# Gathered expert rows in four-rank, 32-token columns, multiplied in two column groups of TensorE

## The chip, the cores and the metric

The kernel runs on one core of a Trainium2 chip. The metric is the device time of one execution in microseconds. Before the change three runs took 4003.78, 4009.28 and 4017.06 us, so the median is 4009.28 us.

## The reference

Two transformer blocks run one after the other on 256 tokens of width 1024, in fp32. The part that the change touches is the expert layer of the first block, run for the main tokens and the context tokens of layer 0 and for the main tokens of layer 1. Each token picks 128 of 16384 experts (8 heads, 16 ranks each). An expert is one row of a table `peer_down` and one of a table `peer_up`, 1024 numbers each:

```python
q = (h @ w_pq).reshape(B, L, PEER_HEADS, 2, PEER_QDIM // 2)
s = jnp.einsum("blhpd,hpkd->blhpk", q, peer_keys)
sv, si = lax.top_k(s, PEER_TOPK)
...
eidx = jnp.take_along_axis(cidx, pos, axis=-1)
gate = jax.nn.softmax(top_s, axis=-1)
...
a = jnp.einsum("tkd,td->tk", peer_down[ee], hh)
act = (gg * jax.nn.gelu(a)).astype(hh.dtype)
return jnp.einsum("tk,tkd->td", act, peer_up[ee])
```

Around it stand latent attention, a Fourier branch, a pooling branch and gates; the second block (feed-forward, convolution, block attention) follows.

## The kernel before, in words

**Stages.** The program is written by hand, engine by engine, from one list of stages. It begins with the modulation products (`mod`) and the first token mixing. Then come three runs of the expert layer, named x0 (main tokens, layer 0), c0 (context tokens, layer 0) and x1 (main tokens, layer 1). A run handles its 256 tokens in two gathers of 128 tokens. This gives six gathers, numbered `G` = 0 to 5 (`GATHERS`, line 46): G 0 and 1 are x0, 2 and 3 are c0, 4 and 5 are x1.

**One gather.** It has 16 groups of 8 ranks. For a rank, GpSimd issues one indirect DMA that brings, for each of the 128 tokens, one table row of 4 KB into one of eight buffers `rows[:, j, :]`, token on its own partition. In the runs x0 and c0 all eight buffers serve the down rows of group n, then the up rows of group n-1, then the down rows of group n+1, and so on (`down`, `up` and `pair` of the GpSimd block, lines 2665 to 2699). A down row may be fetched once the up row two groups back in its buffer is used (`upp_done`). An up row may be fetched once the down row in its buffer is used (`down_done`).

**Down rows (VectorE).** Each is multiplied by the token's vector and summed (line 2072), giving `a8`; a gelu in small steps with one tanh on ScalarE and the gate follow, giving `act8` (lines 2078 to 2093).

**Up rows (TensorE, VectorE).** ScalarE makes a 128x128 diagonal matrix from each column of `act8` (`diags`, line 1552). TensorE multiplies each diagonal with the row buffer in two halves of 512 columns, accumulating in two PSUM banks, `UPB` and `UPB + 1`, over all 128 ranks (`up`, line 1037). In the gathers of `SPLIT` (G 1 and 3), TensorE does only the upper half and VectorE adds the lower one, one instruction per row (`low`, line 2105).

**What sets the order around it.** Between groups each engine runs pieces of other work, placed by hand in two slots per group (`beside_a`, `beside_b`): queries and ranking of the same run, and attention, gates and projections of the next one. On TensorE a group is: pieces of the first slot, `up(n - 1)`, pieces of the second slot. On VectorE it is: `down(n)`, first pieces, `low(n - 1)` in the split gathers, `act_of(n)`, second pieces. On ScalarE it is: `diags(n - 1)`, first pieces, `tanh(n)`, second pieces. The ranking (`route`, line 1962) writes the expert numbers into `idx[t]`. GpSimd copies eight columns at a time into small offset tiles before it issues (`offsets`, line 2659). While a run gathers, TensorE's other products rotate over four PSUM banks (`ROT_GATHER`). Weights of the other pieces come through the SP queue.

The run x1 uses other functions (`by_turns`) and is not changed. The functions, with their line numbers:

Of the kernel before, what the change touches and what calls it, by code (L numbers as in the profile page):

```python
# [13 lines left out]
P = 128  # L14
D = 1024
KT = D // P
TOK = 256
TT = TOK // P
# [31 lines left out]
SPLIT = (1, 3)  # L50
# [322 lines left out]
def build(nc, A, out):  # L373
# [19 lines left out]
    with ctx:  # L393
# [20 lines left out]
        iota = sb("iota", [P, TOP])  # L414
        cvec = sb("cvec", [P, KT, 2])
# [12 lines left out]
        diag = sb("diag", [P, DIAGS, P])  # L428
        nmax, rsum, rinv = (sb(n, [P, 8]) for n in ("nmax", "rsum", "rinv"))
# [115 lines left out]
        ROT_GATHER = [0, 1, 2, 3]  # L545
        ROT2, WIDE = [0, 1, 2, 3], [4, 5, 6, 7]
# [20 lines left out]
        low_done = sem("low_done")  # L567
# [51 lines left out]
        def low_wait(eng, G, g, n):  # L619

            if G in SPLIT:
                eng.wait_ge(low_done, 8 * g + (P * SPLIT.index(G) + n))

# [21 lines left out]
        def _(pe):  # L645
# [4 lines left out]

            def job(key):
                b = banks[0][rot[0] % len(banks[0])]
                rot[0] += 1
# [32 lines left out]
            def start():  # L686
                pe.wait_ge(ld_const, 16 * 6)
# [174 lines left out]
            def att(run, i):  # L862
# [19 lines left out]
                if i >= 2:  # L882
# [3 lines left out]
                    if hh % 2 == 0:  # L886
                        job(("pv", run, hh // 2))
                    pv = ps[:, job_bank["pv", run, hh // 2], :]
# [5 lines left out]
                    if hh % 2:  # L894
                        mm_at["pv", run, hh // 2] = count[0]
                if 1 <= i <= H:
# [90 lines left out]
            def take(run):  # L987
                for b in TAKEN:
                    taken_at[run, b] = uses[b]
                    uses[b] += 1  # L990
                banks[0] = ROT_GATHER

# [37 lines left out]
            def gather(run, t, n0, n1, beside_a, beside_b):  # L1030
# [5 lines left out]

                def up(g, first=False, last=False, G=G):
# [11 lines left out]
                run_stages(beside_a)  # L1049
                if n0 <= 1 < n1 and G in (0, 4):  # L1050
                    taken(pe, run, TAKEN[0:2])
                def group(n):
                    if not is_group(n, 0):
                        up(n - 1, first=is_group(n, 1))
                    elif G in JOINED:
                        up(GROUPS - 1, last=True, G=G - 1)

                groups(pe, n0, n1, group)
                run_stages(beside_b)
                if n1 == GROUPS and G + 1 not in JOINED:  # L1060
                    up(GROUPS - 1, last=True)
# [284 lines left out]
        def _(act):  # L1346
# [14 lines left out]
            def start():  # L1361
                act.wait_ge(ld_const, 16 * 6)
                act.activation(cth[:, :, :], cvec[:, :, :], ACT.Tanh, scale=0.5).then_inc(silu_t, 1)
# [185 lines left out]
            def gather(run, t, n0, n1, beside_a, beside_b):  # L1549
                G = GATHER_NO[run, t]  # L1550

                def diags(g):
                    act.wait_ge(act_ready, g + (GROUPS * G + 1))
# [194 lines left out]
        def _(dve):  # L1748
# [36 lines left out]
            def start():  # L1785
                dve.wait_ge(ld_const, 16 * 6)
# [174 lines left out]

            def route(run, t, k, part_):
# [34 lines left out]
                v(dve.tensor_scalar(idx[t][:, cols], ia[:, cols], float(l * KEYS * KEYS), None, ALU.add))  # L1997
                at_mark(dve, "tope", run, no)
# [58 lines left out]
            def gather(run, t, n0, n1, beside_a, beside_b):  # L2057
# [26 lines left out]
                def act_of(g, first=False):  # L2084
# [4 lines left out]
                    dve.wait_ge(gelu_step, 3 * g + (base + 3))  # L2089
                    if G or not first:  # L2090
                        dve.wait_ge(diag_ready, 8 * g + P * G)
                    gt = gates[t][:, 0:GROUP] if first else gates[t][:, bass.ds(g * GROUP, GROUP)]
                    dve.tensor_tensor(act8[:, :], g1[:, :], gt, ALU.mult).then_inc(act_ready, 1)  # L2093
                    dve.wait_ge(act_ready, g + (GROUPS * G + 1))

                def low_last():

                    base = P * SPLIT.index(G)
                    for j in range(GROUP):
                        dve.wait_ge(row_in[j], 512 * (G + 1))  # L2100
                        dve.wait_ge(low_done, 8 * (GROUPS - 1) + base + j)
                        dve.scalar_tensor_tensor(ps[:, UPB + 1, :], rows[:, j, 512:D], act8[:, j:j + 1], ps[:, UPB + 1, :],
                                                 ALU.mult, ALU.add).then_inc(low_done, 1)

                def low(g, first=False, G=G):

                    low_sum = ps[:, UPB + 1, :]
                    base = P * SPLIT.index(G)
                    for j in range(GROUP):
                        dve.wait_ge(row_in[j], 32 * g + 16 * (32 * G + 3))  # L2110
                        row, weight = rows[:, j, 512:D], act8[:, j:j + 1]
                        if first and j == 0:
                            dve.tensor_scalar(low_sum, row, weight, None, ALU.mult).then_inc(low_done, 1)
                            continue
                        dve.wait_ge(low_done, 8 * g + (base + j))
                        dve.scalar_tensor_tensor(low_sum, row, weight, low_sum, ALU.mult, ALU.add).then_inc(low_done, 1)  # L2116

                def group(n, stages_a=(), stages_b=()):
# [3 lines left out]
                    if first and G - 1 in SPLIT:  # L2122
                        low(GROUPS - 1, G=G - 1)
# [4 lines left out]
                    if G in SPLIT and G + 1 not in JOINED and is_group(n, GROUPS - 1):  # L2128
                        low_last()
# [6 lines left out]
            def sum_of(run, t):  # L2136
# [5 lines left out]
                low_wait(dve, G, 0, P)  # L2142
                dve.tensor_tensor(mb[:, :], up_sum, mb[:, :], ALU.mult).then_inc(sum_read, 1)
# [7 lines left out]
            def fin(run, t):  # L2151
# [16 lines left out]
                if run != "x0" and t == TT - 1:  # L2168
                    for b in TAKEN:
# [258 lines left out]
        def _(sp):  # L2428
            for dst, src in ((cvec[:, :, :], A["cvec"]), (ident[:, :], A["ident"]), (sel[:, :, :], A["sel"]), (rope[:, :, :], A["rope"]),
                             (iota[:, :], A["iota"]), (vecs[:, :], A["vecs"])):  # L2430
# [133 lines left out]
        def _(pool):  # L2564
# [81 lines left out]
            def gather(run, t):  # L2646
# [34 lines left out]
                def up(g, par, last=False, ahead=None, G=G):  # L2681
                    for j in range(GROUP):
                        if last:
                            pool.wait_ge(upp_done, 8 * g + (P * G - GROUP + j + 1))
                            low_wait(pool, G, g, j + 1 - GROUP)
# [8 lines left out]
                def pair(m, until=True, ranked=None):  # L2694
                    down(m * 2, 0, ahead=(iup[1], m * 2 - 1))
                    up(m * 2 - 1, 1, ahead=(idown[1], m * 2 + 1))
                    down(m * 2 + 1, 1, ahead=(iup[0], m * 2))
# [3 lines left out]
                if G in JOINED:  # L2701
                    down(0, 0, (iup[1], GROUPS - 1, idx[GATHERS[G - 1][1]]))
# [3 lines left out]
                down(1, 1, (iup[0], 0))  # L2706
# [13 lines left out]
                if G + 1 not in JOINED:  # L2720
                    offsets(iup[1], GROUPS - 1)
# [112 lines left out]
```

## Time and profile before

| | |
|---|---|
| median of three runs | 4009.28 us |
| lowest, highest run | 4003.78 us, 4017.06 us |
| the profiled execution, first to last instruction (its span) | 4008.0 us |
| TensorE matmul busy | 3299.1 us, 82% |
| VectorE busy | 2521.1 us, 63% |
| ScalarE busy | 936.0 us, 23% |
| GpSimd busy | 1513.9 us, 38% |
| HBM read | 1153.47 MB, 288 GB/s over the span |

For the profiled execution the span is the only time listed; it lies 1.3 us under the median of the runs.

A view by windows gives, for each stretch of time, the busy time of each engine, the granted share of TensorE's clock (1.0 is 2.4 GHz, 0.5 is 1.2 GHz), the busy share of the 16 DMA engines and what they moved per second. A view by source line gives durations (shortest, median, longest). A view of waits says what an engine's idle time ended on. The timeline gives start and duration of instructions in order.

### The profile page before, as it was taken

To read this page: it belongs to the slowest core of one execution; us is meant where nothing else is said; L and a number is where in the kernel's file an instruction comes from. 1 tells how busy PE (TensorE), PEld (TensorE's weight loads), DVE (VectorE), ACT (ScalarE), POOL (GpSimd) and SP (SyncE) were. 2 spreads that over 40 slices of the span, in tenths; PEclk is the share of its full clock that TensorE was granted. 3 is DMA by queue.
4 is the path that set the end of the run, shared out by engine and by line. 5 is a ranking of instruction groups with operands and counts; after the bars stand their busy time and mean duration, and the time that the engine had idled before them with its cause. 6 is when DMAs were issued, how large, how long until landed. Compare 5 with 4: busy or idle time off the path is not lost. (4 is left out here: it accounts for less than half of the span.)

```text
span 4008.0 us, 42773 instructions
## 1 busy us (share of the span) xinstructions
PE 3299.1 (82%) x13606; PEld 2096.9 (52%) x13606; DVE 2521.1 (63%) x5326; ACT 936.0 (23%) x1946; POOL 1513.9 (38%) x1757
## 2 busy tenths in 40 slices
PE   6999987887784897866678777777789979999999
PEld 2475643344361453333346322222289869797798
DVE  2313789457788787677743776666555766565564
ACT  1301211121111111211131111111133633334433
POOL 0000566555565666666600667677700000000000
PEclk7999998998896898987899999999999989999999
DMA  6575999999998999999915999999945315454444
GB/s 265 196 265 209 368 399 360 350 348 369 341 400 327 361 398 368 372 400 406 405 44 186 353 374 395 370 393 388 381 172 190 127 69 188 172 192 172 155 159 157
DMA packets 274031, 1156.77 MB, mean 289 GB/s; under 512 B 30913, under 2 KB 31681, under 8 KB 235458
## 3 DMA queue, kind: packets, MB, share of 16 engines
q0 software_dynamic: 221184, 805.40, 52.4%
q1 hardware_dynamic: 52674, 349.23, 23.6%
q8 instruction: 87, 1.43, 0.1%
q14 instruction: 86, 0.70, 0.0%
HBM read 1153.47 MB, written 1.05 MB: 288 GB/s over the span
## 5 line engine op out<-in xcount | busy, mean ns | idle before, releaser
L1045 PE MATMUL ps<-rows,diag 128*128 128x512 f32 x1536 | 804.1, 673 | 337.2 <-DMA rows<-in_peer_up,iup 324.6
L2072 DVE CUSTOM_DVE_ANT_0 rows<-rows,ps 128x1024 f32<-128x1024 f32 x512 | 610.1, 1219 | 215.3 <-DMA rows<-in_peer_down,idown 191.1
L1045 PEld LDWEIGHTS ps<-rows,diag 128*128 128x128 f32 x1536 | 309.4, 212 | 807.3 <-DMA rows<-in_peer_up,iup 515.4
L1005 PE MATMUL ps<-rows,diag 128*128 128x512 f32 x1024 | 511.3, 624 | 182.2 <-DMA rows<-in_peer_up,iup 175.0
L2656 POOL DMA_INDIRECT rows<-in_peer_down,idown x512 | 488.7, 954 | 364.1 <-PE ps L1045 186.2
L2656 POOL DMA_INDIRECT rows<-in_peer_up,iup x512 | 484.8, 947 | 241.6 <-DVE a L2072 137.1
L1097 PE MATMUL ps<-hT_hi,w_hi 128*128 128x256 f32 x1600 | 453.9, 284 | 8.9 <-DVE hT_lo L2230 8.9
L1099 PE MATMUL ps<-hT_lo,w_hi 128*128 128x256 f32 x1600 | 455.3, 285 | 0.0
L1098 PE MATMUL ps<-hT_hi,w_lo 128*128 128x256 f32 x1600 | 452.9, 283 | 0.0
L1005 PEld LDWEIGHTS ps<-rows,diag 128*128 128x128 f32 x1024 | 176.0, 191 | 516.1 <-DMA rows<-in_peer_up,iup 385.4
L2016 DVE CUSTOM_DVE_ANT_0 rows<-rows,ps 128x1024 f32<-128x1024 f32 x256 | 308.2, 1220 | 210.4 <-DMA rows<-in_peer_down,idown 207.8
L2731 POOL TENSOR_TENSOR ss<-nwt,minus_half 128x1 f32<-128x1 f32 x24 | 13.2, 551 | 1078.6 <-DVE nwt L1776 1078.6
L2220 DVE TENSOR_TENSOR w_lo<-wring,w_hi 128x2048 fp32r<-128x2048 f32 x120 | 274.7, 2291 | 115.2 <-ACT w_hi L1619 113.4
L1558 ACT ACTIVATE diag<-ident,act 128x128 f32<-128x128 f32 x768 | 245.0, 391 | 427.4 <-DVE act L2093 267.7
L1097 PEld LDWEIGHTS ps<-hT_hi,w_hi 128*128 128x128 f32 x1600 | 307.1, 192 | 11.0 <-issue 10.9
L1098 PEld LDWEIGHTS ps<-hT_hi,w_lo 128*128 128x128 f32 x1600 | 306.1, 191 | 0.1
L1099 PEld LDWEIGHTS ps<-hT_lo,w_hi 128*128 128x128 f32 x1600 | 305.0, 191 | 0.0
L2574 POOL DMA_INDIRECT rows<-in_peer_down,idown x256 | 243.0, 949 | 127.7 <-issue 62.8
L2574 POOL DMA_INDIRECT rows<-in_peer_up,iup x256 | 246.2, 962 | 99.8 <-issue 69.7
L1619 ACT ACTIVATE w_hi<-wring 128x2048 fp32r<-128x2048 f32 x120 | 229.2, 1911 | 116.7 <-DMA wring<-in_wdn 86.0
L2116 DVE SCALAR_TENSOR_TENSOR ps<-rows,act,ps 128x512 f32<-128x512 f32 x246 | 185.7, 755 | 88.0 <-DMA rows<-in_peer_up,iup 74.8
L1562 ACT ACTIVATE th<-g 128x8 f32<-128x8 f32 x96 | 19.9, 208 | 844.6 <-DVE g L2026 540.1
(325 smaller groups left out, 4523.9 us busy)
## 6 DMA issues: line engine op xcount, KB each, us to landing
wring<-in_wgu SPq DMA_DIRECT2D x66, 1024.0 KB, 4.8
wring<-in_wdn SPq DMA_DIRECT2D x33, 1024.0 KB, 4.7
wring<-in_wG SPq DMA_DIRECT2D x29, 1024.0 KB, 8.0
rows<-in_wmod SPq DMA_DIRECT2D x27, 1024.0 KB, 8.1
wring<-in_wpq SPq DMA_DIRECT2D x24, 1024.0 KB, 6.9
rows<-in_wgu SPq DMA_DIRECT2D x22, 1024.0 KB, 4.7
wring<-in_wmod SPq DMA_DIRECT2D x21, 1024.0 KB, 7.2
rows<-in_peer_down,idown POOLq DMA_INDIRECT x768, 6.4
```

The lines of the kernel that those rows point to most:

```text
L1005: ins = pe.matmul(ps[:, UPB + half, :], diag[:, j % DIAGS, :], rows[:, s, half * 512:(half + 1) * 512], start=(first and j == 0), stop=(la ...
L1045: ins = pe.matmul(ps[:, UPB + half, :], diag[:, j % DIAGS, :], rows[:, j, half * 512:(half + 1) * 512], start=(first and j == 0), stop=(la ...
L1097: pe.matmul(out_, lh[l_at], rh[r_at], start=start, stop=False, skip_group_check=skip)
L1098: pe.matmul(out_, ll[l_at], rh[r_at], start=False, stop=False, skip_group_check=skip)
L1099: return pe.matmul(out_, lh[l_at], rl[r_at], start=False, stop=stop, skip_group_check=skip)
L1558: act.activation(diag[:, j % DIAGS, :], ident[:, :], ACT.Copy, scale=act8[:, j:j + 1]).then_inc(diag_ready, 1)
L1619: act.activation(W2_HI[c % SLOTS2], W2[c % SLOTS2], ACT.Copy).then_inc(hi_ready, 1)
L2016: dve.tensor_tensor_reduce(out=rows[:, s, :], in0=rows[:, s, :], in1=h_ps, scale=1.0, scalar=0.0, op0=ALU.mult, op1=ALU.add, accum_out=a8[ ...
L2072: dve.tensor_tensor_reduce(out=rows[:, j, :], in0=rows[:, j, :], in1=h_ps, scale=1.0, scalar=0.0, op0=ALU.mult, op1=ALU.add, accum_out=a8[ ...
L2220: dve.tensor_tensor(W2_LO[c % SLOTS2], w, W2_HI[c % SLOTS2].bitcast(f32), ALU.subtract).then_inc(lo_ready, 1)
L2574: pool.indirect_dma_start(out=rows[:, s, :], out_offset=None, in_=table, in_offset=bass.IndirectOffsetOnAxis(ap=offs, axis=0)).then_inc(ro ...
L2656: pool.indirect_dma_start(out=rows[:, j, :], out_offset=None, in_=table, in_offset=bass.IndirectOffsetOnAxis(ap=offs[:, j:j + 1], axis=0)) ...
```

## The change

In the first two runs an up gather no longer brings one rank for 128 tokens. The numbers are rearranged so that buffer column 4s + j holds, on partition 32i + m, rank 4s + i of token 32j + m. So one gather brings four ranks for 32 tokens. It moves the same bytes. The product for one buffer has a 128x32 weight matrix: the four ranks' weights on four stacked diagonals. Its two halves of 512 columns go to two different column groups of the array, j and j + 2 (modulo 4), and write 32 partitions each. TensorE does both halves in all four gathers; `low` and `SPLIT` are gone.

For this, `act8` has to be moved across partitions. VectorE spreads it into a masked 128x32 tile, TensorE multiplies it in four small products with a constant (`move`) into PSUM bank 3, and ScalarE copies the result out and makes eight 128x32 weights. `move(n - 1)` stands ahead of the first slot's pieces on TensorE. Bank 3 leaves the rotation of the other products while x0 and c0 gather. VectorE writes the rearranged numbers, 16 small instructions for each set of ranked heads.

```diff
             def take(run):
-                for b in TAKEN:
+                for b in TAKEN if run == "x1" else [MOVE] + TAKEN:
...
+                def move(g, G=G):
+                    pe.wait_ge(act_ready, g + (GROUPS * G + 1))
+                    for i in range(QUADS):
+                        ins = pe.matmul(ps[QUAD * i:QUAD * (i + 1), MOVE, 0:GROUP], quad_id, act_masked[:, GROUP * i:GROUP * (i + 1)],
+                                        start=True, stop=True, tile_position=(0, QUAD * i), skip_group_check=True)
+                    ins.then_inc(act_sent, 1)
...
-                        for half in range(1 if G in SPLIT else 2):
-                            ins = pe.matmul(ps[:, UPB + half, :], diag[:, j % DIAGS, :], rows[:, j, half * 512:(half + 1) * 512],
-                                            start=(first and j == 0), stop=(last and j == GROUP - 1), skip_group_check=True)
+                        for half in range(2):
+                            qd = QUAD * ((j + 2 * half) % QUADS)
+                            ins = pe.matmul(ps[qd:qd + QUAD, UPB + half, :], quad_w[:, j, :], rows[:, j, half * 512:(half + 1) * 512],
+                                            start=(first and j < QUADS), stop=(last and j >= GROUP - QUADS), tile_position=(0, qd), skip_group_check=True)
                         ins.then_inc(upp_done, 1)
...
+                def group(n, stages_a=()):
                     if not is_group(n, 0):
+                        move(n - 1)
+                        run_stages(stages_a)
                         up(n - 1, first=is_group(n, 1))
...
+                def quad_weights(g):
+                    act.wait_ge(act_sent, g + (GROUPS * G + 1))
+                    act.activation(act_moved[:, :], ps[:, MOVE, 0:GROUP], ACT.Copy).then_inc(act_copied, 1)
+                    act.wait_ge(act_copied, g + (GROUPS * G + 1))
+                    for j in range(GROUP):
+                        if not (G == 0 and is_group(g, 0)):
+                            act.wait_ge(upp_done, 8 * g + (P * G - GROUP + j + 1))
+                        act.activation(quad_w[:, j, :], quad_id, ACT.Copy, scale=act_moved[:, j:j + 1]).then_inc(diag_ready, 1)
...
+            def moved_rows(t, of, l, cols):
+                for i in range(QUADS):
+                    for j in range(QUADS):
+                        src = of[QUAD * j:QUAD * (j + 1), cols].rearrange("p (s i) -> p s i", i=QUADS)[:, :, i]
+                        dst = idx_moved[t][QUAD * i:QUAD * (i + 1), cols].rearrange("p (s j) -> p s j", j=QUADS)[:, :, j]
+                        dve.tensor_scalar(dst, src, float(l * KEYS * KEYS), None, ALU.add)
...
                     if G or not first:
-                        dve.wait_ge(diag_ready, 8 * g + P * G)
...
+                        dve.wait_ge(act_sent, g + GROUPS * G)
+                    dve.tensor_tensor(masked, sent, mask, ALU.mult).then_inc(act_ready, 1)
...
-                    if not first and G in SPLIT:
-                        low(n - 1, is_group(n, 1))
...
-                            if isinstance(g, int) and g < 2:
-                                low_wait(pool, G - 1, g, P - 2 * GROUP + j + 1)
-                            else:
-                                low_wait(pool, G, g, j + 1 - 2 * GROUP)
...
-                down(1, 1, (iup[0], 0))
+                down(1, 1, (iup[0], 0, idx_moved[t]))
```

The sum at a gather's end becomes three VectorE instructions instead of one, because the lower half lies 64 partitions away. SP loads one more small constant (`quad`) ahead of the first weights.

TensorE, first groups of G 0, before. `diag` is the weight, `rows` the buffers; `hT` products are a piece beside the gather.

```order
L978 MATMUL ps<-keysT,shared 128x128 x8
L732 MATMUL ps<-ident,h_ctx 128x128 x16
L914 MATMUL ps<-hT,wring 128x256 x16
L1045 MATMUL ps<-rows,diag 128x512 x16
L914 MATMUL ps<-hT,wring 128x256 x16
L1045 MATMUL ps<-rows,diag 128x512 x16
L914 MATMUL ps<-hT,wring 128x256 x16
```

The same place in the changed kernel (`act_masked` and `quad` are the inputs of `move`):

```order
L988 MATMUL ps<-keysT,shared 128x128 x8
L1051 MATMUL ps<-act_masked,quad 32x8 x4
L740 MATMUL ps<-ident,h_ctx 128x128 x16
L924 MATMUL ps<-hT,wring 128x256 x16
L1064 MATMUL ps<-rows,diag 32x512 x16
L1051 MATMUL ps<-act_masked,quad 32x8 x4
L924 MATMUL ps<-hT,wring 128x256 x16
L1064 MATMUL ps<-rows,diag 32x512 x16
```

Four small products are new ahead of each group's other pieces, and the sixteen up products of a group have 32 columns instead of 128.

VectorE, a group of G 1 after its eight down rows, before. L2078 to L2093 are the gelu and the gate, L1888 to L1901 a piece of attention.

```order
L2078 TENSOR_TENSOR g<-a 128x8
L2080 TENSOR_SCALAR g<-g 128x8
L2082 TENSOR_TENSOR g<-g,a 128x8
L1888 TENSOR_REDUCE nmax<-ps 128x2
L1899 RECIPROCAL rinv<-rsum 128x1
L1901 TENSOR_SCALAR shared<-shared,rinv 128x256
L1899 RECIPROCAL rinv<-rsum 128x1
L1901 TENSOR_SCALAR shared<-shared,rinv 128x256
L2116 SCALAR_TENSOR_TENSOR ps<-rows,act,ps 128x512 x8
L2088 SCALAR_TENSOR_TENSOR g<-th,a 128x8
L2093 TENSOR_TENSOR act<-g,gates 128x8
```

The same group in the changed kernel:

```order
L2130 TENSOR_TENSOR g<-a 128x8
L2132 TENSOR_SCALAR g<-g 128x8
L2134 TENSOR_TENSOR g<-g,a 128x8
L1930 TENSOR_REDUCE nmax<-ps 128x2
L1941 RECIPROCAL rinv<-rsum 128x1
L1943 TENSOR_SCALAR shared<-shared,rinv 128x256
L1941 RECIPROCAL rinv<-rsum 128x1
L1943 TENSOR_SCALAR shared<-shared,rinv 128x256
L2140 SCALAR_TENSOR_TENSOR g<-th,a 128x8
L2143 TENSOR_TENSOR act<-g,gates 128x8
L2150 TENSOR_TENSOR act_masked<-act,quad 128x32
```

The eight instructions on the lower half are gone, and one small masked product stands behind the gate.

## Rows read from the trace of the kernel before

**Rows 1.** Windows of G 0 to 3: PE, PEld, DVE, ACT, POOL, clock, DMA share, GB/s
```profile
395.00:450.00 55.00, 51.49 (x258) 44.84 (x257) 37.37 (x112) 12.01 (x29) 23.63 (x28) 0.97 0.89 346
450.00:650.00 200.00, 180.95 (x528) 100.14 (x527) 164.38 (x457) 32.48 (x91) 130.59 (x149) 0.97 0.99 385
650.00:720.00 70.00, 43.64 (x87) 18.36 (x86) 63.94 (x186) 9.70 (x30) 45.06 (x52) 0.80 0.91 330
720.00:855.00 135.00, 122.47 (x359) 64.36 (x358) 57.38 (x124) 27.39 (x80) 74.48 (x87) 0.96 0.92 348
855.00:1080.00 225.00, 174.79 (x466) 83.67 (x464) 168.97 (x319) 37.55 (x121) 126.24 (x147) 0.89 0.94 354
1080.00:1236.00 156.00, 118.01 (x418) 76.44 (x416) 129.45 (x311) 25.85 (x74) 93.14 (x109) 0.87 1.00 391
1236.00:1337.00 101.00, 52.73 (x115) 22.15 (x115) 86.63 (x221) 17.82 (x50) 62.33 (x72) 0.71 0.88 319
1337.00:1540.00 203.00, 182.09 (x507) 96.74 (x505) 154.18 (x410) 29.48 (x95) 133.47 (x153) 0.97 1.00 392
1540.00:1660.00 120.00, 92.21 (x204) 39.67 (x205) 69.70 (x170) 22.49 (x66) 77.44 (x88) 0.86 0.94 352
1660.00:2014.00 354.00, 243.09 (x615) 118.63 (x613) 268.42 (x483) 55.52 (x172) 234.34 (x271) 0.83 1.00 398
```

**Rows 2.** DMA view of 1660 to 2000 us: GB/s in 40 slices, and the mean
```profile
GB/s 410 406 409 411 369 387 416 411 411 412 408 410 361 342 411 410 407 410 410 412 411 409 413 402 368 414 410 409 410 407 413 412 409 411 375 384 412 411 406 410
DMA packets 36578, 136.98 MB, mean 403 GB/s; under 512 B 4063, under 2 KB 4191, under 8 KB 35794
```

**Rows 3.** Waits of GpSimd from 399 to 2006 us: total, times, longest
```profile
POOL rows L2656 <- PE ps L1045: 189.3, 198, 10.0
POOL rows L2656 <- DVE a L2072: 157.8, 205, 12.5
POOL rows L2656 <- DVE ps L2116: 70.4, 57, 8.6
```

**Rows 4.** Timeline of a group of G 0: GpSimd, TensorE, and VectorE's gate
```profile
503.80 0.94 POOL L2656 DMA_INDIRECT rows<-in_peer_down,idown  x1 [0.78 <-PE ps L1045]
...
494.69 0.94 POOL L2656 DMA_INDIRECT rows<-in_peer_up,iup  x1 [0.30 <-issue]
...
499.29 8.85 PE L1045 MATMUL ps<-rows,diag 128*128 128x512 f32 x20 [0.59 <-DMA rows<-in_peer_up,iup]
507.98 7.07 PE L914 MATMUL ps<-hT,wring 128*128 128x256 f32 x32
...
500.46 0.17 DVE L2093 TENSOR_TENSOR act<-g,gates 128x8 f32<-128x8 f32 x1
```

**Rows 5.** Timeline of TensorE and its weight loads in a modulation stage
```profile
109.29 0.11 PEld L702 LDWEIGHTS ps<-rows,cvec 128*2 128x2 f32 x8 [0.76 <-issue]
109.29 1.04 PE L702 MATMUL ps<-rows,cvec 128*2 128x512 f32 x8
...
110.15 1.04 PE L702 MATMUL ps<-wring,cvec 128*2 128x512 f32 x8
```

**Rows 6.** The lower half on VectorE in G 1 and 3: busy time, windows as above
```profile
855.00:1080.00 225.00, 49.11 (x66) 0.89 0.94 354
1080.00:1236.00 156.00, 36.32 (x49) 0.87 1.00 391
1236.00:1337.00 101.00, 10.41 (x14) 0.71 0.88 319
```

**Rows 7.** A small VectorE step of the ranking; ScalarE's diagonals, 395 to 2014 us
```profile
397.39 0.17 DVE L1997 TENSOR_SCALAR idx<-shared 128x16 uint32<-128x16 f32 x1
...
L1558 ACT ACTIVATE diag<-ident,act 128x128 f32<-128x128 f32 x512 | 166.8, 393 | 414.7 <-DVE act L2093 267.7 <-PE ps L1045 146.9
```

**Rows 8.** Timeline of TensorE at the start, when it does modulation products alone
```profile
15.39 1.89 PE L702 MATMUL ps<-wring,cvec 128*2 128x512 f32 x8 [0.52 <-DMA wring<-in_wmod]
20.37 1.04 PE L702 MATMUL ps<-rows,cvec 128*2 128x512 f32 x8 [0.88 <-DMA rows<-in_wmod]
```

More of the change, by code:

```diff
@@ L49 @@
 SUM_AT = 6
-SPLIT = (1, 3)
+QUAD = 32
+QUADS = P // QUAD
 def keys_stages(r):
@@ L428, in build @@
         diag = sb("diag", [P, DIAGS, P])
+        quad_w = diag[:, 0:2, :].rearrange("p a n -> p (a n)").rearrange("p (j m) -> p j m", j=GROUP)
+        idx_moved = [diag[:, 4 + t, :].bitcast(u32) for t in range(TT)]
+        act_masked = sb("act_masked", [P, QUADS * GROUP])
+        act_moved = sb("act_moved", [P, GROUP])
         nmax, rsum, rinv = (sb(n, [P, 8]) for n in ("nmax", "rsum", "rinv"))
@@ L649, in _ @@
             chunk_no = [0]
+            open_bank = [None]
             def job(key):
-                b = banks[0][rot[0] % len(banks[0])]
-                rot[0] += 1
+                while True:
+                    b = banks[0][rot[0] % len(banks[0])]
+                    rot[0] += 1
+                    if b != open_bank[0]:
+                        break
                 if uses[b]:
@@ L887, in att @@
                         job(("pv", run, hh // 2))
+                        open_bank[0] = job_bank["pv", run, hh // 2]
                     pv = ps[:, job_bank["pv", run, hh // 2], :]
@@ L987, in take @@
             def take(run):
-                for b in TAKEN:
+                for b in TAKEN if run == "x1" else [MOVE] + TAKEN:
                     taken_at[run, b] = uses[b]
                     uses[b] += 1
-                banks[0] = ROT_GATHER
+                banks[0] = ROT_GATHER if run == "x1" else [b for b in ROT_GATHER if b != MOVE]
             def by_turns(run, t, n0, n1, beside_a, beside_b):
@@ L1997, in route @@
                 v(dve.tensor_scalar(idx[t][:, cols], ia[:, cols], float(l * KEYS * KEYS), None, ALU.add))
+                if run != "x1":
+                    moved_rows(t, ia, l, cols)
                 at_mark(dve, "tope", run, no)
@@ L2089, in act_of @@
                     dve.wait_ge(gelu_step, 3 * g + (base + 3))
+                    gt = gates[t][:, 0:GROUP] if first else gates[t][:, bass.ds(g * GROUP, GROUP)]
+                    dve.tensor_tensor(act8[:, :], g1[:, :], gt, ALU.mult).then_inc(act_made, 1)
+                    dve.wait_ge(act_made, g + (GROUPS * G + 1))
                     if G or not first:
[L2091 to L2092 removed]
@@ L2093, in act_of @@
[L2093 to L2116, printed above, removed]
+                        dve.wait_ge(act_sent, g + GROUPS * G)
@@ L2141, in sum_of @@
                 dve.wait_ge(upp_done, P * (G + 1))
-                low_wait(dve, G, 0, P)
-                dve.tensor_tensor(mb[:, :], up_sum, mb[:, :], ALU.mult).then_inc(sum_read, 1)
+                if run == "x1":
+                    dve.tensor_tensor(mb[:, :], up_sum, mb[:, :], ALU.mult).then_inc(sum_read, 1)
+                    return
+                dve.tensor_tensor(mb[:, 0:512], ps[:, UPB, :], mb[:, 0:512], ALU.mult)
+                for at_ in (0, 2 * QUAD):
+                    here, there = slice(at_, at_ + 2 * QUAD), slice(2 * QUAD - at_, 4 * QUAD - at_)
+                    ins = dve.tensor_tensor(mb[here, 512:D], ps[there, UPB + 1, :], mb[here, 512:D], ALU.mult)
+                ins.then_inc(sum_read, 1)
             def residual(run, t):
@@ L2168, in fin @@
                 if run != "x0" and t == TT - 1:
-                    for b in TAKEN:
+                    for b in TAKEN if run == "x1" else [MOVE] + TAKEN:
                         dve.sem_inc(bank_free[b], 1)
@@ L2694, in pair @@
                 def pair(m, until=True, ranked=None):
-                    down(m * 2, 0, ahead=(iup[1], m * 2 - 1))
+                    down(m * 2, 0, ahead=(iup[1], m * 2 - 1, idx_moved[t]))
                     up(m * 2 - 1, 1, ahead=(idown[1], m * 2 + 1))
-                    down(m * 2 + 1, 1, ahead=(iup[0], m * 2))
+                    down(m * 2 + 1, 1, ahead=(iup[0], m * 2, idx_moved[t]))
                     up(m * 2, 0, ahead=(idown[0], m * 2 + 2, idx[t], ranked) if until else None)
@@ L2701, in gather @@
                 if G in JOINED:
-                    down(0, 0, (iup[1], GROUPS - 1, idx[GATHERS[G - 1][1]]))
+                    down(0, 0, (iup[1], GROUPS - 1, idx_moved[GATHERS[G - 1][1]]))
                     up(GROUPS - 1, 1, ahead=(idown[1], 1), G=G - 1)
```

47 lines of the change are left out of this document (28 added, 19 removed).

## The prediction

> **What bounds the kernel now.** I read the windows first, cut where the rate of the transfers changes. The four gathers of the first two runs fill 395 to 2014 us, and there the 16 DMA engines are 0.88 to 1.00 busy while no compute engine is full for long [rows 1]. Multiply each stretch's GB/s by its length and add up: 602 MB go through in 1619 us. The question is how fast they could go. The DMA view of the late part of the split gather G 3 shows a flat top of 407 to 416 GB/s with short dips, mean 403 over 340 us [rows 2]. That is a ceiling: the same value stands for slice after slice, whatever the engines do. I take 403 as what can be held.
>
> Then I read what GpSimd waits for, since it issues every gather. Over the four gathers it waits 189.3 us for up products, 157.8 us for down rows on VectorE and 70.4 us for the lower half on VectorE [rows 3]. The timeline of a group of G 0 shows the first of these: down rows go out one per 0.94 + 0.78 = 1.72 us, because an up product must release each buffer, while up rows go out one per 0.94 + 0.30 = 1.24 us [rows 4]. Eight of the slow ones cost 8 x 0.48 = 3.8 us per group against GpSimd's own pace. But this group lies in 450 to 650 us, which already moves 385 GB/s [rows 1]; most of the 3.8 us is hidden by transfers still in flight. So a faster TensorE is worth only what brings a stretch up to 403 GB/s, and nothing beyond.
>
> **The up products.** They cost 1.72 us a row in G 0: four passes in one column of the array, as the pace in rows 4 shows. What two column groups cost is seen in the modulation products, which put four fp32 products of 128 rows by 512 columns into four column groups: eight passes take 1.04 us, and the next eight start 110.15 - 109.29 = 0.86 us after the first [rows 5]. So the halves should run side by side, 0.86 us a row, and rows j and j + 1 use different groups and can overlap too. This is below the 1.24 us at which rows can come. The bounds: 0.43 us (all four groups full) to 1.72 us (no overlap); I take 0.86, as the row has the same operation and form but for 2 weight columns instead of 32.
>
> The Trainium skill has a rule against this (TensorE: Matmul & The Clock Gate, Part 3, "What overlaps and what doesn't"): a weight load overlaps a running matmul only when the row groups differ, and here all weights span the same rows. By it a row would stay near 1.72 us or above, and the time would be rival 3's. The trace disagrees: eight weight loads lie within 0.11 us of the start of the first of these products [rows 5].
>
> **Moving the weights.** One masked product on VectorE (0.17 us by the row of a small step [rows 7], about 0.4 with its wait), four products of 8 columns on TensorE (under 1 us, since four with 512 columns take 1.04 [rows 5]), a copy and eight 128x32 weights on ScalarE (at most the 0.39 us each of the 128x128 ones [rows 7]): together under 5 us. This is covered. The gate of a group of G 0 is done at 500.6 us, TensorE ends the older up products at 508.1 and only then comes to the new `move`, and a gap for the first slot's piece of 7.07 us follows [rows 4]. Were the cover gone, 64 groups would pay 2 to 4 us each. The new wait on TensorE stands in front of the first slot's pieces; queued behind it are these pieces and the up products, and ScalarE and GpSimd wait for those. As the gate is 7 us early, it costs nothing here.
>
> **The rearranged numbers.** 16 instructions for each of twelve sets, 0.17 to 0.2 us each [rows 7]: about 3 us a set. The first set stands ahead of the first gather, in the open: +3.2 us. The other eleven lie beside gathers; they matter where VectorE is full, 650 to 720 us above all. The SP queue gets one constant ahead of the first weights, 0 to 0.6 us. The sums at the gathers' ends are three instructions for one, +1 us, in the open only for the last. **In the open: +5 us.** The number and size of the gathers, and GpSimd's copies, stay.
>
> **The lower half on VectorE** goes: 49.1, 36.3 and 10.4 us in three stretches, and more in G 3 [rows 6]. In exchange TensorE does both halves of G 1 and 3, but at 0.86 us a row this is the pace that one half has there now.
>
> **The sum.** For each stretch: its length less its bytes at 403 GB/s is the excess that can go [rows 1]; then what I leave.
>
> - 395 to 450: ranking and queries before the first up rows. Excess 7.8, gain 0.
> - 450 to 650: 77.0 MB need 191.1. Excess 8.9, gain 6.
> - 650 to 720: 23.1 MB need 57.3, excess 12.7. VectorE is busy 63.9 of 70 with ranking and gets 5 us more (a set, three masks). Gain 0.
> - 720 to 855: 47.0 MB need 116.6, excess 18.4. VectorE has room (57.4). Gain 15.
> - 855 to 1080: 79.7 MB need 197.6, excess 27.4. VectorE falls from 169.0 to about 127, but chains of attention pieces remain. Gain 18.
> - 1080 to 1236: excess 4.6, gain 3.
> - 1236 to 1337: 32.2 MB need 79.9, excess 21.1. VectorE falls from 86.6 to about 79; at the 91% that it reaches when full (63.9 of 70) this is 87 us. Gain 14.
> - 1337 to 1540: excess 5.5, gain 4.
> - 1540 to 1660: 42.2 MB need 104.8, excess 15.2; VectorE is at 69.7. Gain 12.
> - 1660 to 2014: excess 4.4, gain 3.
>
> 75 us gained, 5 paid: 70. The profiled span is 4008.0 us, 1.3 under the median of 4009.3, so I forecast 4009.3 - 70 = **3939 us**. Late next in the gathers is the transfers' own rate, with VectorE close behind where it ranks. Stages before and after are not touched.
>
> **Rivals.**
> 1. *The ceiling is reached everywhere.* Excess without the first stretch is 118 us, and with 5 paid the time is 3896; at 410 instead of 403 GB/s 602 MB need 1468 us and it is near 3865. Against it: VectorE is full at 650 to 720. Chance 0.11.
> 2. *The stalls belong to the pieces beside.* The stretches with the largest excess are those with attention and ranking, and three banks in place of four could hold TensorE there. Then only the paced stretches gain: 6 + 7 + 4 + 12 - 5 = 24, time 3985. Chance 0.14.
> 3. *The halves don't overlap with 32 columns.* Then the change doesn't do what it says: G 0 and 2 stay, G 1 and 3 go from one half per row to 1.72 us a row. VectorE's relief (7 us at 1236 to 1337) and about 10 us lost in G 1, where TensorE's other work is about 86 us of 225, with the 5 paid: about 4017. Rows 5 speak against it. Chance 0.08.
> 4. *The clock (the other side).* TensorE works less, and where it works less the granted clock falls: 0.71 and 0.80 where it is busy 52 and 62% of the time, 0.97 where it is busy 90% [rows 1]. At 1.2 GHz a set of eight passes takes 1.89 us where it takes 1.04 at 2.4 [rows 8], so 0.86 us becomes about 1.72 us a row unless neighbouring rows overlap, now in all four gathers, and the pieces beside take twice as long. G 0 and 2 then pay about 0.6 us in 32 groups, G 3 (354 us for 16 groups, 22.1 each) goes to 8 x (1.72 + 1.24) = 23.7, +26 us, and with 5 paid it is 4009 + 19 + 26 + 5 = about 4060. It decides once the mean clock of the gathers falls below about 0.6. Against it: G 3, with one half per row, holds 0.83 at 398 GB/s [rows 1], and modulation products with only 2 columns got the full clock (1.04 us at 20.37 [rows 8]). Chance 0.09.
>
> **How the numbers follow.** The forecast keeps 0.58; its own range is 3915 to 3965. To leave out no more than 2 in 10, the range reaches to 3880 (most of rival 1) and 4005 (rival 2 whole, the edge of rival 3): **3880 to 4005**. A change of under 0.3%, 12 us, can't be told from none. Faster: 0.58 + 0.11 + 0.14, less 0.02 for rival 2's weak end, 0.81. Same: 0.02 and rival 3, 0.10. Slower: rival 4, 0.09.
>
> **What would show it.** Right: the four gathers take about 1550 us at about 390 GB/s; GpSimd's wait for up products falls from 189 us to under 60; the four passes of a row's two halves start two and two, 0.43 us apart; TensorE's clock in G 0 falls from 0.97 to between 0.8 and 0.9; VectorE has no lower half and stays 90% busy at 650 to 720. Wrong: up rows still released 1.72 us apart (rival 3), a clock under 0.6 (rival 4), TensorE idle long on `move`, or GB/s unchanged in 855 to 1080 (rival 2).

## The result, and the profile after

The changed kernel takes 3977.4 us (median of 4 runs, 3972.8 to 3981.15) beside 4007.41 us for the kernel before on the same chip. The ratio is 0.9919 with a 95% interval of 0.9901 to 0.9938: 0.8% faster. The medians lie 30 us apart; against the 4009.3 us from which the forecast of 3939 us started it is 32 us. So less than half of the expected 70 us came. The time lies inside the range of 3880 to 4005, and nearest to rival 2's 3985.

The gathers alone account for it. Each is measured here from its first down row to the first down row of the next (G 3: to the end of the issue of its last up row):

| us | G 0 | G 1 | G 2 | G 3 | sum |
|---|---|---|---|---|---|
| before | 402.8 | 433.4 | 390.2 | 379.5 | 1605.9 |
| after | 394.3 | 436.5 | 369.5 | 371.8 | 1572.1 |
| difference | -8.5 | +3.1 | -20.7 | -7.7 | -33.8 |

The prediction's stretches, put together by gather (a stretch that spans two is shared by length), gave 15, 27, 27 and 6 us. G 0 gave 8.5, G 2 20.7, G 3 7.7, and G 1 lost 3. The windows cut at those times, in the order G 0 to G 3, say the same as rates (us, then busy time of PE, PEld, DVE, ACT, POOL, the clock, the DMA share, GB/s); before it was 368, 364, 363 and 399 GB/s:

```profile
400.40:794.70 394.30, 272.95 (x1146) 123.03 (x1144) 312.54 (x916) 55.75 (x206) 242.40 (x279) 0.83 0.96 374
794.70:1231.20 436.50, 312.42 (x1398) 156.82 (x1396) 246.61 (x597) 67.95 (x246) 247.62 (x289) 0.85 0.94 360
1231.20:1600.70 369.50, 227.62 (x920) 73.36 (x918) 306.85 (x860) 53.72 (x209) 249.79 (x288) 0.77 0.98 387
1600.70:1972.50 371.80, 253.85 (x1046) 93.15 (x1044) 190.66 (x394) 52.63 (x205) 254.71 (x296) 0.83 1.02 407
```

G 3 runs at the flat top of [rows 2], and G 2 comes near it. G 0 and G 1 do not. Two shorter stretches hold most of what is missing; the same view, cut to them:

```profile
640.00:720.00 80.00, 31.27 (x122) 4.50 (x120) 75.12 (x230) 6.83 (x31) 45.46 (x52) 0.70 0.82 308
...
821.00:890.00 69.00, 39.84 (x200) 23.76 (x200) 31.03 (x68) 11.93 (x45) 31.55 (x37) 0.78 0.79 298
```

In the first VectorE is busy 75.1 of 80 us. In the second nothing is full: VectorE works 31 of 69 us and TensorE 40.

What TensorE waits for in G 0 to 3 (total, times, longest):

```profile
PE ps L1064 <- DMA rows<-in_peer_up,iup: 431.7, 281, 17.6
PE ps L924 <- ACT shared L1501: 24.8, 2, 13.2
PE ps L691 <- DVE keysT L1862: 15.8, 2, 12.6
...
PE ps L1051 <- DVE act_masked L2150: 3.1, 2, 2.9
```

The up products (L1064) wait for their rows, as they should. The new `move` (L1051) waits 3.1 us in all. New are waits of 12 to 13 us at L924 and L691, the gates' products and the normalisation's; before, no wait of TensorE on another engine's result was longer than 3.5 us there.

GpSimd's waits, the rows that answer to [rows 3]:

```profile
POOL rows L2690 <- DVE a L2124: 201.2, 208, 15.5
...
POOL rows L2690 <- PE ps L1064: 179.9, 196, 12.2
```

The lower half on VectorE (70.4 us) is gone, but the wait for up products is 179.9 us where I said under 60.

TensorE's timeline in G 0 and G 1 shows the products themselves, the rows that answer to L1045 in [rows 4]:

```profile
500.33 1.05 PE L1064 MATMUL ps<-rows,diag 128*32 128x512 f32 x4 [0.23 <-DMA rows<-in_peer_up,iup]
...
500.33 0.62 PE L1064 MATMUL ps<-rows,diag 128*32 128x512 f32 x2 [0.23 <-DMA rows<-in_peer_up,iup]
...
500.78 0.60 PE L1064 MATMUL ps<-rows,diag 128*32 128x512 f32 x2
...
501.61 1.05 PE L1064 MATMUL ps<-rows,diag 128*32 128x512 f32 x4 [0.23 <-DMA rows<-in_peer_up,iup]
...
514.41 1.92 PE L1064 MATMUL ps<-rows,diag 128*32 128x512 f32 x4 [3.32 <-DMA rows<-in_peer_up,iup]
...
857.17 3.64 PE L1064 MATMUL ps<-rows,diag 128*32 128x512 f32 x32
...
857.17 0.64 PE L1064 MATMUL ps<-rows,diag 128*32 128x512 f32 x4
...
857.63 0.61 PE L1064 MATMUL ps<-rows,diag 128*32 128x512 f32 x4
...
857.17 0.16 PEld L1064 LDWEIGHTS ps<-rows,diag 128*32 128x32 f32 x8 [0.33 <-issue]
```

A row is four passes. Alone it takes 1.05 us, and rows that come one by one are done as they land, 1.28 us apart. The rows x2 and x4 are the same instructions in narrower windows: a lone row's passes start two at a time, 0.45 us apart. Where a lone row takes 1.92 us, TensorE is at its lower level, 1.2 GHz (the granted clock is 0.50 from 514 to 517 us; as in [rows 8], 1.89 to 1.04). When all eight rows are there, the passes start four at a time, and 32 of them take 3.64 us, 0.46 us a row: near the lower bound of the prediction's 0.43 to 1.72.

### The profile page after: what moved, and what is told of

The parts are those of the page before. It is cut to its first block and busy times, and to the rows that moved or that the text cites. A ratio compares the mean times of both kernels' runs of the same rounds, so it can differ in the third digit from the quotient of the medians.

```text
span 3973.4 us, 44413 instructions
## 1 busy us (share of the span) xinstructions
PE 3116.8 (78%) x14630; PEld 1886.4 (47%) x14630; DVE 2384.3 (60%) x5334; ACT 897.4 (23%) x2010; POOL 1506.2 (38%) x1757
## 3 DMA queue, kind: packets, MB, share of 16 engines
HBM read 1153.49 MB, written 1.05 MB: 291 GB/s over the span
## 5 line engine op out<-in xcount | busy, mean ns | idle before, releaser
L1064 PE MATMUL ps<-rows,diag 128*32 128x512 f32 x2048 | 585.9, 764 | 435.4 <-DMA rows<-in_peer_up,iup 431.7
L1015 PE MATMUL ps<-rows,diag 128*128 128x512 f32 x1024 | 517.1, 632 | 179.1 <-DMA rows<-in_peer_up,iup 169.1
L1064 PEld LDWEIGHTS ps<-rows,diag 128*32 128x32 f32 x2048 | 81.7, 121 | 899.5 <-DMA rows<-in_peer_up,iup 869.1
L1015 PEld LDWEIGHTS ps<-rows,diag 128*128 128x128 f32 x1024 | 178.7, 193 | 516.1 <-DMA rows<-in_peer_up,iup 381.6
L924 PE MATMUL ps<-hT,wring 128*128 128x256 f32 x928 | 212.9, 389 | 27.5 <-ACT shared L1501 24.8
L924 PEld LDWEIGHTS ps<-hT,wring 128*128 128x128 f32 x928 | 177.7, 194 | 61.4 <-issue 23.9
```

Of the source, the lines that this page charges most:

```text
L924: last = pe.matmul(b[:, dt * TOK:(dt + 1) * TOK], w[:, k * 256 + dt * P:k * 256 + (dt + 1) * P], hT[:, k, :], start=(k == 0), stop=(k == K ...
L1064: ins = pe.matmul(ps[qd:qd + QUAD, UPB + half, :], quad_w[:, j, :], rows[:, j, half * 512:(half + 1) * 512], start=(first and j < QUADS), ...
```

## The two places that hold the missing time

**TensorE waits for a bank (821 to 890 us, and 1073).** These rows are from the timeline of three engines around the first wait: VectorE's row maximum, ScalarE's exponential that needs it, TensorE's gate products, and GpSimd's next down row.

```profile
846.62 0.69 DVE L1930 TENSOR_REDUCE nmax<-ps 128x2 f32<-128x512 f32 x1
...
847.34 0.47 ACT L1501 ACTIVATE shared<-ps,nmax 128x256 f32<-128x256 f32 x1 [11.83 <-DVE nmax L1930]
...
848.51 8.74 PE L924 MATMUL ps<-hT,wring 128*128 128x256 f32 x32 [13.17 <-ACT shared L1501]
...
859.14 0.94 POOL L2690 DMA_INDIRECT rows<-in_peer_down,idown  x1 [12.23 <-PE ps L1064]
```

The row maximum of the attention scores stands behind eight down rows (and, here, the sums at the end of G 0) on VectorE. ScalarE waits 11.83 us for it, and TensorE 13.17 us for ScalarE, which still reads scores out of the bank that the gate products are to have. The up products stand behind the gate products, and GpSimd waits 12.23 us for them. Before, in the same group of ranks, ScalarE had nearly the same wait, but TensorE had begun its gate products at 846.90 without any:

```profile
846.90 7.07 PE L914 MATMUL ps<-hT,wring 128*128 128x256 f32 x32
...
858.08 0.47 ACT L1472 ACTIVATE shared<-ps,nmax 128x256 f32<-128x256 f32 x1 [10.42 <-DVE nmax L1888]
```

The third wait, at 1073 us, is that of L691: 12.62 us for VectorE, in front of the normalisation's products.

**VectorE rearranges numbers (G 0 and G 2).** The numbers of one set of ranked heads, in order, and then rearranged:

```profile
644.35 0.20 DVE L2047 TENSOR_SCALAR idx<-shared 128x64 uint32<-128x64 f32 x1
644.58 3.33 DVE L2010 TENSOR_SCALAR diag<-shared 32x16 uint32<-32x16 f32 x16
```

Eleven of the twelve sets stand in groups of eight ranks (counted from 0 in each gather). Six of these groups grow by 3.3 to 5.5 us each: in G 0 the groups 3, 7, 10 and 12 (10: 25.5 to 30.2 us), in G 2 the groups 10 and 14 (10: 22.3 to 27.8). In these VectorE was 86 to 96% busy before already. The other five change by between -4 and +1 us; in two of them VectorE was under 80% busy before, two lie in G 1, where its lower half is gone, and one, group 1 of G 2, was 95% busy and still did not grow.

My theory from here on: column groups work as forecast, and two side effects, the missing bank and the 16 small instructions, take back some 20 and 15 us. The rivals: the halves don't overlap well enough, the new `move` chain costs, or VectorE's relief alone is the gain.

## The experiments

The ratios are to the kernel before, run on the same chip each time (4009 to 4010 us). The changed kernel itself was not run again: differences from it are taken from its 3977.4 us, beside which the kernel before took 4007.4, so some 3 us of such a difference may be of the measuring.

**1. The kernel before with three banks.** Bank 3 is withheld while x0 and c0 gather, as in the change, with the change's rule that the rotation steps over a bank still being written; nothing else.

```diff
-                banks[0] = ROT_GATHER
+                banks[0] = ROT_GATHER if run == "x1" else [b for b in ROT_GATHER if b != MOVE]
```

> The kernel before with one thing of the change alone: bank 3 leaves the rotation while x0 and c0 gather. Theory (the lost bank cost about 20 us of the expected gain): 10 to 30 us slower than before, with two waits of over 8 us of TensorE on the softmax of the attention pieces near 840 and 870 us and one of over 8 us in front of the broadcasts of a norm near 1070 us, as the changed kernel has them. Rival (the gain was lost to TensorE's lower clock or to the new move, and the waits on banks are covered): within 6 us of before.

Measured: 4030.03 us, 1.0047 (1.0033 to 1.0060), 20 us slower; G 1 takes 451.8 us for 433.4. The same two waits appear, at the same pieces (L922 and L689 here):

```profile
PE ps L922 <- ACT shared L1480: 21.5, 2, 12.2
PE ps L689 <- DVE keysT L1828: 13.6, 2, 12.6
```

So the missing bank alone makes these waits, without column groups or four ranks in a row.

**2. The kernel before with the rearranged numbers.** VectorE computes them as well; nobody reads them.

> The kernel before with the 16 small instructions per set of ranked heads added on VectorE, writing a scratch tile that nobody reads. Theory (a set costs more than forecast where VectorE is full): 10 to 25 us slower, 3.2 us before the first gather and 3 to 5 us in each of the three or four groups where VectorE is busy over 90%. Rival (they lie in VectorE's idle time, as the forecast had it): 3 to 6 us slower.

Measured: 4040.27 us, 1.0071 (1.0055 to 1.0086), 30 us slower by the medians, 28 by the ratio. G 0 grows by 6.4 us, G 1 by 5.5, G 2 by 10.2, and the first down row goes out 5.6 us later (in kernels that are equal up to there it varies by 3 to 5 us). This is above the expectation of 10 to 25. The lower half on VectorE, which this kernel still has, can explain it in G 1 alone; why G 2 grows by 10 is not shown.

**3. The changed kernel with the attention pieces placed later.** In slot 32 and following the gate products come ahead of the attention pieces, and one normalisation moves from slot 50 to 51. Nothing is removed.

```diff
-    place(32, heads("c0"))
     place(32, early[9:], 2)
+    place(32, heads("c0"))
...
-    place(50, [("norm", "c0", 1), ("hT", "c0", 1)] + [("pq", "c0", c) for c in range(9)])
+    place(51, [("norm", "c0", 1), ("hT", "c0", 1)] + [("pq", "c0", c) for c in range(9)])
```

> The changed kernel with the same work in a slightly other order: the three gate products that share slots with attention stand ahead of the attention piece, and the norm of c0 and what follows it come one slot later, behind the up products of their group. Three banks stay. Theory (lost bank): the three long waits of TensorE go, 15 to 30 us faster than the changed kernel, 3947 to 3962. Rival (clock or move): no change, 3977 within 6 us.

Measured: 3955.37 us, 0.9865 (0.9850 to 0.9881), 22 us less than the change. The three long waits are gone and only G 1 changes, from 436.5 to 414.3 us. The stretch of the stalls, in the windows:

```profile
821.00:871.00 50.00, 41.20 (x192) 21.14 (x192) 30.77 (x72) 12.23 (x48) 31.54 (x38) 0.86 1.00 386
```

The same two groups of ranks are done in 50 us instead of 68, at 386 GB/s instead of 298.

**4. The same place in the kernel before**, with its four banks (ScalarE gets one wait on its own earlier copy, which is long over).

> The kernel before, with four banks, and with the attention pieces' new place alone (one wait of ScalarE on itself added, which is long over). Theory (the new place mends only what the missing bank costs): within 7 us of the kernel before, 4002 to 4016. Rival (the place is better by itself, whatever the number of banks): 15 to 25 us faster, 3984 to 3994.

Measured: 4004.86 us, 0.9990 (0.9976 to 1.0004), no difference that can be told. The new place is worth 22 us with three banks and at most 10 with four, so it mends mainly the bank's cost. A part may still be a better order: in this profile G 1 takes 426.0 us, 7 less than before.

**5. The changed kernel with one instruction a set** in place of 16. The rearrangement is left out.

```diff
-                for i in range(QUADS):
-                    for j in range(QUADS):
...
+                dve.tensor_scalar(idx_moved[t][:, cols], of[:, cols], float(l * KEYS * KEYS), None, ALU.add)
```

> The changed kernel with one instruction per set in place of 16; it leaves out the rearrangement of the expert numbers, so the up rows belong to other tokens. Theory (numbers cost about 15 us): 10 to 25 us faster than the changed kernel, 3952 to 3967. Rival (covered): 3 to 6 us faster, the part before the first gather alone.

Measured: 3962.7 us, 0.9887 (0.9872 to 0.9903), 15 us less than the change. G 0 falls from 394.3 to 382.9 and G 2 from 369.5 to 365.6; G 1 stays (437.0).

**6. Both corrections at once.**

> The changed kernel with both corrections at once: the attention pieces' place (as in the kernel that ran at 3955) and one instruction for each set's numbers in place of 16 (as in the kernel that ran at 3963; the rearrangement is left out, so up rows are fetched for other tokens). Theory (the two are separate costs: one holds TensorE in the third and fourth group of gather G 1, the other fills VectorE in gathers G 0 and G 2): the savings of 22 and 15 us add, time 3935 to 3948, which is the forecast's 3939. Rival (both shorten the same waits, or the transfers take it back): 3950 or more.

Measured: 3938.14 us, 0.9832 (0.9805 to 0.9859). The savings add: 3977.4 - 22.0 - 14.7 = 3940.7. The windows of its four gathers:

```profile
401.90:783.00 381.10, 269.39 (x1159) 125.14 (x1157) 299.16 (x841) 56.69 (x207) 243.14 (x280) 0.83 0.98 385
783.00:1195.30 412.30, 320.26 (x1394) 154.12 (x1396) 238.63 (x567) 68.53 (x246) 248.61 (x288) 0.89 0.98 382
1195.30:1560.90 365.60, 227.79 (x924) 73.13 (x922) 296.68 (x800) 53.72 (x209) 252.47 (x289) 0.78 1.00 392
1560.90:1931.10 370.20, 252.07 (x1048) 92.86 (x1044) 190.33 (x394) 52.18 (x204) 255.34 (x296) 0.84 1.02 407
```

All four now move 382 to 407 GB/s. Against the kernel before they are 22, 21, 25 and 9 us shorter, where the forecast's stretches gave 15, 27, 27 and 6. Without its two side effects the change gives what was forecast for it with them. (The rearrangement is left out here too, so this is no kernel to use.)

**7. Both halves of a row in one column group.** Rows j and j + 1 still use different ones. The sum at a gather's end, not shown, follows the new place of the upper half.

```diff
-                            qd = QUAD * ((j + 2 * half) % QUADS)
+                            qd = QUAD * (j % QUADS)
```

> The changed kernel with both halves of a row in the same column group, so that they cannot run side by side. Theory (the overlap is what the gain of G 0 and 2 stands on): a row takes 1.7 us or more again, now in all four gathers, 30 to 70 us slower than the changed kernel, 4007 to 4047. Rival (the transfers hide it anyway): within 10 us of 3977.

Measured: 3989.24 us, 0.9953 (0.9937 to 0.9968), 12 us more than the change, not 30 to 70. My expectation forgot the overlap of neighbouring rows: rows j and j + 1 still run side by side, so one row need not fill several column groups. So this did not test the overlap, only a lone row's length.

**8. All rows and halves in one column group** after the first group of a gather (the sums are then of other tokens).

```diff
+                            qd = QUAD * ((j + 2 * half) % QUADS) if first else 0
```

> The changed kernel with all rows and both halves in the first column group after the first group of a gather (the sums are then of other tokens). All else, the relief of VectorE too, stays. Theory (what gains is that passes in different column groups run side by side): a row takes four passes one after another, up products are again spaced by 1.7 us, and now both halves of G 1 and G 3 too; time 4020 to 4080, gathers G 2 and G 3 390 us or longer. Rival (the gain is VectorE's relief and the new order of the waits): within 12 us of 3977.

Measured: 4088.73 us, 1.0198 (1.0171 to 1.0226): 111 us slower than the change, above the expected 4020 to 4080. TensorE's timeline in G 3, and GpSimd's waits:

```profile
1699.44 7.03 PE L1064 MATMUL ps<-rows,diag 128*32 128x512 f32 x16
```

```profile
POOL rows L2690 <- PE ps L1064: 333.1, 318, 12.6
```

16 passes take 7.03 us, 0.44 us each, one after another, and GpSimd's wait for them is 333 us. The operation and the size are those of the 32 passes in 3.64 us above; only the column group differs.

**9. The kernel before without the split**: both halves on TensorE in all gathers.

> The kernel before with no gather split: TensorE does both halves in all four gathers with the 128x128 diagonals, VectorE none. Theory (the relief of VectorE alone brings little, since a row of 1.72 us then paces G 1 and 3 too): 10 to 40 us slower than before. Rival (VectorE's relief is the gain of the change): 10 to 30 us faster.

Measured: 4058.42 us, 1.0132 (1.0114 to 1.0150), 49 us slower. The split that the change gives up was worth that.

**10. The changed kernel without moving the weights.** TensorE's four small products and ScalarE's copy are left out (the weights are then of other tokens); the bank stays withheld.

> The changed kernel without the four products that move the weights across partitions and without the copy behind them; ScalarE makes the weights from the masked tile, so the sums are of wrong weights. Bank 3 stays out of the rotation. Theory (the move is covered): within 6 us of the changed kernel, 3971 to 3983. Rival (the new wait on TensorE ahead of the first slot's pieces costs): 10 to 30 us faster.

Measured: 3970.54 us, 0.9906 (0.9890 to 0.9922), 7 us below the change, just outside the expected 6, with overlapping intervals. G 1 takes 427.2 us for 436.5. The move costs little: 7 us at most by these medians, perhaps nothing.

**11. A version that computes all: the placement of experiment 3, and the 16 copies on ScalarE.**

> The changed kernel with the order of the run with the gate products ahead of attention and the norm one slot later, and with the 16 small instructions per set moved from VectorE to ScalarE, behind its tanh. Three banks stay. If the two costs found so far add up (22 us and about 15 us): 3935 to 3948. If VectorE's relief does not show because transfers are at their rate: 3950 to 3957.

Measured: 3950.25 us, 0.9854 (0.9839 to 0.9869). G 0 takes 387.3 us, but its second group 44.4 instead of 36.6. GpSimd waits 3.71 us there for numbers that it does not need yet, which I took for the cause.

**12. The same, with that wait moved** to where GpSimd copies the rearranged numbers, and the copies at a slot's start behind the weights.

> A version that computes all: the attention pieces' new place, the 16 copies of each set on ScalarE, and now behind its 32-column weights; GpSimd waits for the rearranged numbers only where it copies them for up rows. Theory (the version before this lost about 8 us in the second group of gather G 0, 44.4 us against 36.6, because GpSimd waited there for numbers that it did not need yet): that group falls to 37 us or less, time 3940 to 3947. Rival (the group is long for another reason, such as ScalarE's 3.5 us ahead of the weights): 3948 or more.

Measured: 3950.83 us, 0.9851 (0.9829 to 0.9874), no better. The group still takes 44.4 us. GpSimd goes on at once, but then waits longer, for the up products; ScalarE's and GpSimd's timelines:

```profile
435.40 3.48 ACT L1578 ACTIVATE diag<-idx 32x4 uint32<-32x4 uint32 x16
438.91 0.18 ACT L1603 ACTIVATE act_moved<-ps 128x8 f32<-128x8 f32 x1
```

```profile
454.89 0.94 POOL L2706 DMA_INDIRECT rows<-in_peer_down,idown  x1 [10.76 <-PE ps L1066]
```

The copies for the second set were queued at the end of the slot before, and so still lie ahead of the weights of this group. TensorE then waits 4.95 us for ScalarE's copies of `hT` (1.43 in the changed kernel), and its gate products take 9.74 us for 7.14. So the rival was right: the group is long for another reason, and these copies are part of it. Putting them behind these weights was not tried. Of kernels that compute all, these two are the fastest, 59 us under the kernel before.

## Why the prediction came out as it did

**The ladder.** Three steps lead from the kernel before (4010) to the changed one: giving up the split, +49 (4058); the four-rank rows with their weights, numbers and bank, but no overlap, +30 (4089); the overlap of column groups, -111 (3977). The middle step is less than the bank and the numbers cost by themselves, 20 and 15 to 30; what makes up the difference is not shown.

**Right: the ceiling.** G 3 reaches 407 GB/s where 403 was taken from [rows 2], and in no version does it go above 408.

**Right: the up products.** With 1.05 us for a lone row and 0.46 for rows that wait, they keep up with rows that come every 1.24 us [rows 4]. The sign named for it came too: the passes of a lone row start two and two, 0.45 us apart for 0.43. The Trainium skill's rule on weight loads (TensorE: Matmul & The Clock Gate, Part 3, "What overlaps and what doesn't") lets a weight load overlap a running product only in another row group. Here all weights span the same 128 rows, and 32 products with a load each take 3.64 us in four column groups, against 7.03 us for 16 in one; eight loads lie within 0.16 us of the start of the first four products. The runs don't bear the rule out for these fp32 products.

**Right: moving the weights**, taken as covered: 3.1 us of waits, and at most 7 us in experiment 10.

**Wrong: a bank less, in the stretch 855 to 1080 ("Gain 18").** The first of the three waits falls at its seam with the stretch before: its group ran from 829 to 861 us in the kernel before. The working counted VectorE's relief and left "chains of attention pieces" as remaining. The missing bank was put at nothing in the sum; it stood only in rival 2, as something that could hold TensorE, without a price. VectorE's relief came (169.0 us in [rows 1], 119.9 in the same window after), but TensorE now stood still behind those chains, and G 1 gained nothing. The sign named for rival 2, an unchanged rate at 855 to 1080, came: 342 GB/s after 354. Cost: 20 us in experiment 1, 22 in experiment 3. [rows 1] could have warned: the stretch had no full engine and 354 GB/s, so its limit was an order of waits, in which a bank less can cost.

**Wrong: the rearranged numbers ("In the open: +5 us").** The duration was right, 2.8 to 3.4 us for the forecast's 3 us a set. What failed is that only the first set was charged. Of the other eleven the text says that they matter where VectorE is full, and then charged nothing beyond a gain of 0 at 650 to 720. In six groups of G 0 and G 2 a set is finished where VectorE is 86 to 96% busy with down rows and the ranking that ends in it, and each of these groups grew by about the set's duration or more. Cost: 15 us in experiment 5. Whether the 3.2 us charged ahead of the first gather are there can't be told: the first down row goes out at 399.2 to 404.3 us in five kernels with these instructions on VectorE and at 396.8 to 401.9 in six without.

70 less these two is 33, and 32 was measured. Rival 2 came near for half a reason, and its near hit is luck: its bank was real, but the ranked stretches lost to the numbers and not to the pieces beside.

**Wrong: "GpSimd's wait for up products falls to under 60".** It is 179.9 us, and still 158.7 in experiment 6, where the gathers run near the ceiling. When transfers are the limit, the up products wait for rows (431.7 us), and GpSimd waits for the products: a wait for TensorE that is in part one for the DMA. This is read from the two waits and was not tested. TensorE's pace still shows in it, as experiment 8 has 333.1 us, but it does not fall to nothing with a fast TensorE, and [rows 3] could not tell me how much of its 189.3 us was of which kind.

**Clock.** At 450 to 650 us it fell from 0.97 to 0.82, as forecast, and to 0.70 at 640 to 720; rival 4's point, a mean under 0.6, is not reached (0.82 over the four gathers). In experiment 8 the same products, one after another, kept 0.90 to 0.94 in the four gathers and were slower by 111 us.

## What to carry to other kernels

A change that takes a buffer or a bank from a shared rotation can have a price of its own: look, ahead of time, for the pieces that read a bank late (behind another engine's long queue) and ask which product comes round to that bank next. Charge small instructions by where they stand and not by the mean load of their engine: work that is due at the end of a busy stretch falls into the busy stretch. And where a wait for one engine may itself be a wait for transfers, judge the engine by its own timeline, not by who waits for it.

## What was not expected of the hardware

fp32 products of 128x32 weights and 512 columns take 0.62 us each by the records, yet 32 of them in four column groups take 3.64 us together: four start within 0.02 us of each other, and the next four 0.43 to 0.46 us later, while in one column group (experiment 8) they start one by one, 0.43 us apart. Their 32 weight loads of 0.11 us each fit into the same 3.64 us. A lone row, with two passes in each of two column groups, takes 1.05 us. A sixteenth of the work in one instruction is no cheaper than all of it: the numbers of a set take 0.20 us as one 128x64 step on VectorE and 3.33 us as 16 steps of 32x16, 0.21 us apiece; ScalarE's 16 copies of 32x4 take 3.48.
